# Delta rule of a two-layer block: lower weight halves of the z product on GpSimd, one half-turn's preparation moved into the inversion, one attention tile moved into the last turn

## The chip, the core and the metric

One core of a Trainium2 chip. The metric is device time in microseconds (us). Before the change the kernel took 2542.52 us (median of three runs, 2541.48 to 2542.91).

## The reference

The reference is a two-layer network followed by a third block. Only that third block matters here: eight heads of a gated delta rule over 512 tokens in chunks of 128, beside a dilated window attention.

```
proj = h @ w_in                       # q, k, v, z of the delta rule, then the attention's parts
o_a  = gated_delta_rule(q, k, v, g, beta)
y_a  = rms_norm_2(o_a, dn_norm_w) * silu(za)
y_a  = y_a @ w_proj_a
...
t_inv = triangular_solve(eye + lmat, eye)      # per chunk and head
v_new = u_c - w_c @ state
o_c   = q_c @ state + a_c @ v_new
state = state * gl + k_c^T @ v_new
```

## The kernel before, in words

Every matrix product is made of three float32 matmuls: a weight tile (128 columns of outputs, 1024 numbers a partition) is split into an upper half `w_hi`, which ScalarE writes (L341), and a lower half `w_lo` = raw - upper, which VectorE writes (L399) or, where a product asks for it, GpSimd (L384, `Flow.pool`). TensorE then multiplies upper by upper, upper by lower, and lower by upper (L489). A piece is one k-block of a tile: three matmuls of 512 columns. A tile has eight pieces. The raw tiles come two ahead by SyncE's DMA queue; raw, upper and lower have two buffers each, so the halves of tile i + 2 wait for the matmuls of tile i.

`delta_rule` (L2888) makes one block of instructions for all engines. It works on eight half-turns (four chunks of 128 tokens, two groups of four heads, called G). Its stages:

1. the triangular matrices of all half-turns (`low`), sent out to DRAM in blocks of 32;
2. the preparation of half-turn 0 (`begin`: turned values and keys, attention decays, `grow`, queries);
3. `solve`: VectorE inverts all blocks of 32 at once, in 31 steps of two instructions (L3246, L3250). Beside it TensorE runs the z product (`flow`, seven tiles `dz`, one PSUM accumulator `dr_acc`), whose results ScalarE copies to `s_z` (L540);
4. the inverted blocks go to DRAM (GpSimd's queue, L3114) and come back in place (L2975, half of the first group by ScalarE's queue, the rest by GpSimd's); ScalarE masks them into `dr_xt` (L3179), VectorE turns them (L3296) and masks a part (L3299);
5. the turns: for each half-turn m, TensorE's `product5`, `change5`, `product6`, `change6` (L3342) finish the inverse, while the half-turn before reads and updates the state (`old_state`, `new_values`, `read_out`, `update`) and the preparation of half-turn m runs in between. One more turn, the drain, finishes half-turn 7.

The order on each engine is not found by a planner at run time: `in_order` yields pieces with lengths, `slots` gives times to the pieces of `flow`, and `merged` sorts both into one list that every engine follows. The times only set the order. Every engine works its own list strictly in that order, with semaphore waits.

After it comes another block (L4092): `NormedReadout` (L3790) takes the root mean square norm of the eight heads' outputs in two batches of four, multiplies by silu(z), and splits the result into upper and lower halves (`s_o_hi` on ScalarE, `s_o_lo` on VectorE). Beside it run two products: `dp0`, the first attention group (six tiles of `da0`), and then `pa`, which takes the halves that the readout makes. One buffer `no_roots` holds the roots of a batch, so the second batch's roots (ScalarE, two Ln and one Exp) wait until the first batch has been multiplied.

Of the kernel before, what the change touches and what calls it, by code (L numbers as in the profile page):

```python
# [7 lines left out]
ALU = mybir.AluOpType  # L8
# [208 lines left out]
class Flow:  # L217
# [156 lines left out]
    def pool(self, pool):  # L374
# [11 lines left out]
        for i in range(self.given, self.n + self.then):  # L386
            split(i)

# [1180 lines left out]
def recurrence_and_mix(K, A, h_hi, h_lo, q, v, z, y_mlp, weights, x, g, nxt):  # L1569

    nc = K.nc
    with ExitStack() as c:
# [39 lines left out]
        with K.block() as block:  # L1612
# [7 lines left out]
            @block.gpsimd  # L1620
            def _(pool):
                flow.pool(pool)
                flow_g.pool(pool)
# [764 lines left out]
def layer1(K, nc, A, x, col, mods, scale2, od, y_hi, y_lo):  # L2388

    with ExitStack() as odd:  # L2390
# [13 lines left out]
        with ExitStack() as c:  # L2404
# [45 lines left out]
            with K.block() as block:  # L2450
# [12 lines left out]
                @block.gpsimd  # L2463
                def _(pool):
                    for f in (f1, f2, f3):
                        f.pool(pool)
# [421 lines left out]
def delta_rule(K, qkv, by_token, spare, cst, joins, make_flow):  # L2888
# [9 lines left out]
    with ExitStack() as c:  # L2898
# [25 lines left out]
        flow = make_flow(c, [c.enter_context(nc.psum_tensor("dr_acc", [P, LAT], F32))])  # L2924
# [5 lines left out]
        def by_group(names):  # L2930
# [9 lines left out]
            "vt_full values_in old_full v_new v_full v_out o_full o_out up_full state_in")  # L2940

# [35 lines left out]
        def in_order(own_pieces):  # L2977
# [45 lines left out]
            for step in range(BLOCK - 1):  # L3023
                at("solve", 0, step)
                yield 0.7
            for m in range(HALVES + 1):
# [10 lines left out]
                if m > 0:  # L3037
# [10 lines left out]
                if m > 0:  # L3048
# [5 lines left out]
                if m > 0:  # L3054
# [5 lines left out]
                if m > 0:  # L3060
# [4 lines left out]
                if m > 0:  # L3065
# [15 lines left out]
                if m > 0:  # L3081
# [8 lines left out]
        found = ends[3 * HALVES + 5 + BLOCK - 1]  # L3090
        flow.low_turns = [4] * flow.n
        with_low, with_begin, with_solve = 2, 5, 37
        real = flow.n * flow.kt
        slots = (even(with_low, 3.0, made_low) + even(with_begin, made_low, begun)
                 + even(with_solve, begun, found - 0.7)
                 + even(real - with_low - with_begin - with_solve, found - 0.6, found - 0.1)
                 + even(flow.slots - real, found + 0.5, found + 10))
        order = merged([end - length for end, length in zip(ends, lengths)], slots)
        with K.block() as block:
            @block.sync  # L3100
            def _(sp):
                weave([], flow.sp(sp))

            @block.gpsimd
            def _(pool):
                half = HALVES * GH // 2
                for e in range(2):
# [3 lines left out]
                                   out_blocks[heads].rearrange("g b i j -> (g b) i j")).then_inc(gathered, 16)  # L3111
                pool.wait_ge(solved, 2 * (BLOCK - 1))
                for heads, signal in ((first, spilled0), (others, spilled1)):
                    pool.dma_start(in_blocks[heads].rearrange("g b i j -> (g b) i j"),  # L3114
                                   b_out[heads.start * NB:heads.stop * NB]).then_inc(signal, 16)
                pool.wait_ge(spilled0, 16)
                put_back(pool, first, range(NB // 2, NB), returned0)
                pool.wait_ge(spilled1, 16)
                put_back(pool, others, range(NB), returned1)

            @block.scalar
            def _(act):
# [75 lines left out]
                def out(G, s):  # L3198
# [5 lines left out]
                                       "values_out": values_out, "out": out}), flow.act(act))  # L3204

            @block.vector
            def _(dve):
# [115 lines left out]
                def new_state(G, s):  # L3323
                    dve.wait_ge(up_full[G], s + 1)
                    dve.wait_ge(state_in[G], s + 1)
                    for h in range(GH):
# [9 lines left out]
                      flow.dve(dve))  # L3336

            @block.tensor
            def _(pe):
# [38 lines left out]
                def values_turn(G, s):  # L3378
                    if s or G:
# [7 lines left out]
                def attn_decays(G, s):  # L3387
                    pe.wait_ge(after_in[G], TURNS + s + 1)
                    if s or G:
# [14 lines left out]
                def keys_turn(G, s):  # L3404
                    if s or G:
# [9 lines left out]
                def product5(G, s):  # L3415
                    pe.wait_ge(part_in[G], 2 * s + 1)
                    pe.wait_ge(x_in[G], s + 1)
                    if s or G:
                        pe.wait_ge(kend_in[1 - G], earlier(G, s))
                    else:  # L3420
                        pe.wait_ge(low_exp[0], TURNS)
                    each_head(bank[G][0], lambda h: part[:, G, hc(h)], lambda h: X[:, G, hc(h)], p5_full[G])

                def change5(G, s):
# [7 lines left out]
                    else:  # L3432
                        pe.wait_ge(lowt_out[G], TURNS)
                        pe.wait_ge(low_made[G], TURNS)
                    each_head(bank[G][1], lambda h: XT[:, G, hc(h)], lambda h: XL[:, G, hc(h)], x5_full[G])
# [38 lines left out]
                def update(G, s):  # L3474
                    pe.wait_ge(kend_in[G], s + 1)
                    if s * NG + G + 1 < HALVES:
# [8 lines left out]
                                       "read_out": read_out, "update": update}), flow.pe(pe))  # L3485
# [304 lines left out]
class NormedReadout:  # L3790
# [4 lines left out]
    TIMES = (0.3, 1.2, 2.1, 3.0, 4.0, 4.9, 5.8, 6.7, 8.5, 9.5, 10.5, 12.5, 14, 15.5, 17, 18.5, 19.5, 24, 25, 27, 28.5,  # L3795
             30, 31.5, 33, 34.5)

    def __init__(self, K, c, o, z, weights, hi, lo):
# [3 lines left out]
        self.roots = c.enter_context(nc.sbuf_tensor("no_roots", [P, Q, LAT], F32))  # L3802
# [8 lines left out]
    def act(self, act):  # L3811
        nc, Q = self.nc, self.Q

        def root(b):
            act.wait_ge(self.total, (b + 1) * Q)
            if b:
# [547 lines left out]
```

## Time and profile before

| | before |
|---|---|
| median of three runs | 2542.52 us |
| the profiled execution | 2543.22 us, of which its span 2541.4 us |
| TensorE busy in the span | 2437.8 us (96%) |
| VectorE, ScalarE, GpSimd busy | 1614.9, 989.0, 184.7 us |
| delta rule block | from 1938 to 2115 us of the span |
| readout block | from 2115 to 2202 us of the span |

Times in the rows are microseconds from the start of the span. PE is TensorE, DVE VectorE, ACT ScalarE, POOL GpSimd, SP SyncE; a q behind the name is the engine's sequencer, which issues DMAs. The number in square brackets at a row's end is how long the engine stood idle just before, and what ended it.

### The profile page before, as it was taken

To read this page: it belongs to the slowest core of one execution; us is meant where nothing else is said; L and a number is where in the kernel's file an instruction comes from. 1 tells how busy PE (TensorE), PEld (TensorE's weight loads), DVE (VectorE), ACT (ScalarE), POOL (GpSimd) and SP (SyncE) were. 2 spreads that over 40 slices of the span, in tenths; PEclk is the share of its full clock that TensorE was granted. 3 is DMA by queue.
4 is the path that set the end of the run, shared out by engine and by line. 5 is a ranking of instruction groups with operands and counts; after the bars stand their busy time and mean duration, and the time that the engine had idled before them with its cause. 6 is when DMAs were issued, how large, how long until landed. Compare 5 with 4: busy or idle time off the path is not lost. (4 is left out here: it accounts for less than half of the span.)

```text
span 2541.4 us, 35350 instructions
## 1 busy us (share of the span) xinstructions
PE 2437.8 (96%) x14241; PEld 2066.7 (81%) x14241; DVE 1614.9 (64%) x2653; ACT 989.0 (39%) x1376; POOL 184.7 (7%) x201
## 2 busy tenths in 40 slices
PE   8998999999999999999999999999999899989998
PEld 3887788888888888885667998997778797777787
DVE  5887697666677676634444774764796676344744
ACT  5225565432211222235544331333454245244633
POOL 0110011000000000001100000000251000000000
PEclk9999999999999999999999999999999999999999
DMA  7650011323344333221103444432222201212232
GB/s 263 199 175 26 18 34 51 116 76 99 98 143 135 98 100 109 89 79 41 42 1 108 129 141 138 130 117 77 85 81 69 63 2 57 93 54 71 82 101 91
DMA packets 69621, 233.96 MB, mean 92 GB/s; under 512 B 12001, under 2 KB 16609, under 8 KB 68946
## 3 DMA queue, kind: packets, MB, share of 16 engines
q1 hardware_dynamic: 48706, 173.17, 21.2%
q0 software_dynamic: 15984, 57.94, 7.2%
q8 instruction: 113, 1.85, 0.3%
q10 hardware_dynamic: 4768, 0.59, 0.1%
q14 instruction: 50, 0.41, 0.1%
HBM read 227.74 MB, written 3.15 MB: 91 GB/s over the span
## 5 line engine op out<-in xcount | busy, mean ns | idle before, releaser
L399 DVE TENSOR_TENSOR w_lo<-w_raw,w_hi 128x1024 fp32r<-128x1024 f32 (+2 forms) x253 | 323.1, 1277 | 317.9 <-ACT w_hi L341 316.4
L341 ACT ACTIVATE w_hi<-w_raw 128x1024 fp32r<-128x1024 f32 (+4 forms) x284 | 298.1, 1050 | 252.4 <-PE late_acc L489 89.9
L489 PE MATMUL mid_acc<-mid_h_hi,w_hi 128*128 128x258 f32 x832 | 279.4, 336 | 1.5 <-DVE mid_od_fq L657 1.0
L489 PE MATMUL mid_acc<-mid_h_hi,w_lo 128*128 128x258 f32 x832 | 279.0, 335 | 0.0
L489 PE MATMUL mid_acc<-mid_h_lo,w_hi 128*128 128x258 f32 x832 | 277.1, 333 | 0.0
L489 PE MATMUL late_acc<-late_h_hi,w_hi 128*128 128x258 f32 x704 | 199.2, 283 | 0.0
L489 PE MATMUL late_acc<-late_h_hi,w_lo 128*128 128x258 f32 x704 | 198.4, 282 | 0.0
L489 PE MATMUL late_acc<-late_h_lo,w_hi 128*128 128x258 f32 x704 | 197.7, 281 | 0.0
L489 PEld LDWEIGHTS mid_acc<-mid_h_hi,w_hi 128*128 128x128 f32 x832 | 157.3, 189 | 19.3 <-issue 2.4
L489 PEld LDWEIGHTS mid_acc<-mid_h_lo,w_hi 128*128 128x128 f32 x832 | 157.5, 189 | 18.6 <-issue 1.2
L489 PEld LDWEIGHTS mid_acc<-mid_h_hi,w_lo 128*128 128x128 f32 x832 | 156.8, 189 | 16.1
L489 PEld LDWEIGHTS late_acc<-late_h_lo,w_hi 128*128 128x128 f32 x704 | 133.6, 190 | 0.5 <-issue 0.5
L489 PEld LDWEIGHTS late_acc<-late_h_hi,w_hi 128*128 128x128 f32 x704 | 133.1, 189 | 0.5 <-issue 0.5
L489 PEld LDWEIGHTS late_acc<-late_h_hi,w_lo 128*128 128x128 f32 x704 | 132.7, 188 | 0.0
L489 PE MATMUL mid_acc<-mid_y_hi,w_hi 128*128 128x256 f32 (+1 forms) x384 | 129.3, 337 | 0.7 <-DVE w_lo L399 0.4
L489 PE MATMUL mid_acc<-mid_y_hi,w_lo 128*128 128x256 f32 (+1 forms) x384 | 128.6, 335 | 0.0
L489 PE MATMUL mid_acc<-mid_y_lo,w_hi 128*128 128x256 f32 (+1 forms) x384 | 128.5, 335 | 0.0
L133 DVE CUSTOM_DVE_ANT_0 mid_scratch<-mid_side_raw,mid_rows 128x1024 f32<-128x1024 f32 x96 | 117.4, 1223 | 1.7
L489 PE MATMUL dq_acc<-s_h_hi,w_hi 128*128 128x512 f32 x208 | 88.7, 427 | 5.5 <-DVE s_h_lo L2623 4.2
L489 PE MATMUL qvz_acc<-ev_h_hi,w_hi 128*128 128x256 f32 (+1 forms) x256 | 87.1, 340 | 0.0
L489 PE MATMUL qvz_acc<-ev_h_lo,w_hi 128*128 128x256 f32 (+1 forms) x256 | 86.9, 339 | 0.0
L489 PE MATMUL qvz_acc<-ev_h_hi,w_lo 128*128 128x256 f32 (+1 forms) x256 | 86.0, 336 | 0.0
(559 smaller groups left out, 5922.4 us busy)
## 6 DMA issues: line engine op xcount, KB each, us to landing
w_raw<-in_up SPq DMA_DIRECT2D x88, 512.0 KB, 3.5
mid_side_raw<-in_ada_t POOLq DMA_DIRECT2D x48, 512.0 KB, 3.8
w_raw<-in_down SPq DMA_DIRECT2D x32, 704.0 KB, 4.1
qvz_side_raw<-in_ada_t POOLq DMA_DIRECT2D x32, 512.0 KB, 4.1
w_raw<-in_dn_qkv SPq DMA_DIRECT2D x26, 512.0 KB, 3.5
late_side_raw<-in_ada_t POOLq DMA_DIRECT2D x24, 512.0 KB, 4.2
w_raw<-in_da SPq DMA_DIRECT2D x18, 512.0 KB, 3.5
w_raw<-in_ev_qvz SPq DMA_DIRECT2D x16, 512.0 KB, 4.2
```

The source lines that it names most:

```text
L133: nc.vector.tensor_tensor_reduce(out=self.scratch, in0=self.raw[:, j, :], in1=self.rows[:, m, :], scale=1.0, scalar=0.0, op0=ALU.mult, op1 ...
L341: nc.scalar.activation(K.whi[:, g % 2, 0:width], K.raw[:, g % 2, 0:width], ACT.Copy).then_inc(K.hi_done, 1)
L399: nc.vector.tensor_tensor(K.wlo[:, g % 2, 0:width], K.raw[:, g % 2, 0:width], K.whi[:, g % 2, 0:width].bitcast(F32), ALU.subtract).then_in ...
L489: last = nc.tensor.matmul(self.acc[i % len(self.acc)][:, at:at + width], left[:, j, cols], right[k][:, moving:moving + width], start=((i, ...
```

## The change

- The z product has `low_on_pool`: its lower halves, and that of the first attention tile behind it, go from VectorE to GpSimd. They stand in GpSimd's list between the DMAs of the inversion (the `yield` in `Flow.pool` makes that possible; two other places only follow that form).
- The z product gets a second accumulator, the bank `bank[1][0]`, which is free until the turns.
- The preparation of half-turn 1 moves from turn 1 into the 31 steps of the inversion (TensorE and ScalarE) and to just behind them (VectorE).
- 50 of the 56 pieces of the z product now stand ahead of the first turn; six stand inside it, in three pairs.
- The first of the six tiles of `da0` becomes a product of its own, `following`, with its eight pieces in the drain. `dp0` keeps five tiles.
- `NormedReadout` gets a second roots buffer (a free part of `qkv`), so that the second batch's Ln and Exp come right behind the first; its list has 21 entries in place of 25.

```diff
@@ Flow.pool
         for i in range(self.given, self.n + self.then):
             split(i)
+            yield
@@ delta_rule
-        flow = make_flow(c, [c.enter_context(nc.psum_tensor("dr_acc", [P, LAT], F32))])
+        acc = [c.enter_context(nc.psum_tensor("dr_acc", [P, LAT], F32))[:, :], bank[1][0]]
+        flow = make_flow(c, acc, low_on_pool=True)
+        def take_next(act, f, i):
+            act.wait_ge(old_full[0], TURNS)
+            act.wait_ge(f.mm_done, i + 1)
+            f.took(nc.scalar.activation(next_out, f.out(i), ACT.Copy), i)
+        following = make_next(c, acc, [(0, take_next)], flow, low_on_pool=True)
@@ in_order
             for step in range(BLOCK - 1):
                 at("solve", 0, step)
-                yield 0.7
+                if step == 8:
+                    at("values_turn", 1)
+                    at("attn_decays", 1)
+                    at("attn_exp", 1)
+                if step == 13:
+                    at("grow_decays", 1)
+                    at("grow_exp", 1)
+                if step == 18:
+                    at("keys_turn", 1)
+                    at("queries", 1)
+                yield 0.9
+            at("values", 1)
+            at("mask_attn", 1)
+            at("keys", 1)
+            at("weigh_attn", 1)
+            at("weigh_queries", 1)
+            yield 9.0
...
-                if m > 0:
+                if m > 1:
                     at("values_turn", m)
...
-        with_low, with_begin, with_solve = 2, 5, 37
+        with_low, with_begin, with_solve, first_turn = 2, 5, 34, (1.0, 2.0, 4.5, 5.5, 7.5, 8.5)
...
+        last = [drain + t for t in (1.2, 2.5, 4.0, 6.2, 8.0, 10.2, 10.6, 11.0)]
@@ delta_rule, GpSimd
+                lower_halves = flow.pool(pool)
+                next(lower_halves)
                 for e in range(2):
                     pool.wait_ge(exported[e], 16 * NB)
...
+                for _ in range(4):
+                    next(lower_halves)
                 pool.wait_ge(solved, 2 * (BLOCK - 1))
...
+                next(lower_halves)
                 pool.wait_ge(spilled0, 16)
                 put_back(pool, first, range(NB // 2, NB), returned0)
                 pool.wait_ge(spilled1, 16)
                 put_back(pool, others, range(NB), returned1)
+                weave([], lower_halves)
+                weave([], following.pool(pool))
@@ NormedReadout
-        self.roots = c.enter_context(nc.sbuf_tensor("no_roots", [P, Q, LAT], F32))
+        self.roots = [c.enter_context(nc.sbuf_tensor("no_roots", [P, Q, LAT], F32))[:, :, :], roots]
...
             if n == 4:
                 root(0)
-            if 12 <= n < 16:
+            if n == 11:
+                root(1)
+            if 12 <= n < 20:
                 upper(n - 12)
-            if n == 17:
-                root(1)
-            if 20 <= n < 24:
-                upper(n - 16)
```

First place: GpSimd's list in the delta rule block. `w_lo` is a lower half, the DMAs from `dr_xt` send the inverted blocks out, and those to `dr_lowt` bring them back. Before:

```order
L3110 DMA dr_part<-dr_out_blocks 64x1024 x2
L3114 DMA dr_in_blocks<-dr_xt 32x1024
L3114 DMA dr_in_blocks<-dr_xt 96x1024
L2975 DMA dr_lowt<-dr_in_blocks 32x8x32 x2
L2975 DMA dr_lowt<-dr_in_blocks 32x24x32 x4
```

and now:

```order
L384 TENSOR_TENSOR w_lo<-w_raw,w_hi 128x1024
L3146 DMA dr_part<-dr_out_blocks 64x1024 x2
L384 TENSOR_TENSOR w_lo<-w_raw,w_hi 128x1024 x4
L3152 DMA dr_in_blocks<-dr_xt 32x1024
L3152 DMA dr_in_blocks<-dr_xt 96x1024
L384 TENSOR_TENSOR w_lo<-w_raw,w_hi 128x1024
L2987 DMA dr_lowt<-dr_in_blocks 32x8x32 x2
L2987 DMA dr_lowt<-dr_in_blocks 32x24x32 x4
L384 TENSOR_TENSOR w_lo<-w_raw,w_hi 128x1024 x2
```

Five lower halves now stand ahead of the DMAs that send the inverse out, and a sixth between these and the DMAs that bring it back.

Second place: ScalarE's list in the readout block, from the first batch's roots on. `s_qkv<-dp_acc` copies a finished tile of `dp0`, `w_hi` is an upper half, `s_o_hi` the upper half of a head. Before:

```order
L3825 ACTIVATE no_roots<-no_roots 128x2048
L540 ACTIVATE s_qkv<-dp_acc 128x512
L341 ACTIVATE w_hi<-w_raw 128x1024
L3829 ACTIVATE s_o_hi<-s_qkv 128x512
L540 ACTIVATE s_qkv<-dp_acc 128x512
L341 ACTIVATE w_hi<-w_raw 128x1024
L3829 ACTIVATE s_o_hi<-s_qkv 128x512 x3
L540 ACTIVATE s_qkv<-dp_acc 128x512
L341 ACTIVATE w_hi<-w_raw 128x1024
```

and now:

```order
L3868 ACTIVATE no_roots<-no_roots 128x2048
L541 ACTIVATE s_qkv<-dp_acc 128x512
L341 ACTIVATE w_hi<-w_raw 128x1024
L3865 ACTIVATE s_qkv<-no_ps,eps 128x1024 x2
L3868 ACTIVATE s_qkv<-s_qkv 128x2048
L3872 ACTIVATE s_o_hi<-s_qkv 128x512
L541 ACTIVATE s_qkv<-dp_acc 128x512
L341 ACTIVATE w_hi<-w_raw 128x1024
L3872 ACTIVATE s_o_hi<-s_qkv 128x512 x4
L541 ACTIVATE s_qkv<-dp_acc 128x512
L3872 ACTIVATE s_o_hi<-s_qkv 128x512
L341 ACTIVATE w_hi<-w_raw 128x1024
```

The second batch's Ln and Exp now stand ahead of the second `w_hi` of this piece, and the third `w_hi` stands behind the upper halves of six heads in place of four.

Third place: VectorE's list in the readout block, from the seventh head (the norm L3912, the product with silu(z) L3917, the head's lower half L3921) to the products' lower halves:

```order
L3912 SCALAR_TENSOR_TENSOR s_qkv<-s_qkv,cols 128x512
L3917 TENSOR_TENSOR s_qkv<-s_qkv,s_z 128x512
L3921 TENSOR_TENSOR s_o_lo<-s_qkv,s_o_hi 128x512
L400 TENSOR_TENSOR w_lo<-w_raw,w_hi 128x1024
L3912 SCALAR_TENSOR_TENSOR s_qkv<-s_qkv,cols 128x512
L3917 TENSOR_TENSOR s_qkv<-s_qkv,s_z 128x512
L3921 TENSOR_TENSOR s_o_lo<-s_qkv,s_o_hi 128x512 x3
L400 TENSOR_TENSOR w_lo<-w_raw,w_hi 128x1024 x9
```

The first `w_lo` here is that of the fifth and last tile of `dp0`; it stands behind seven heads' norms, where the `w_lo` of the fifth tile before stood behind six.

## Rows read from the trace of the kernel before

**Rows 1.** The page's head: the profiled execution's span.
```profile
span 2541.4 us, 35350 instructions
```
**Rows 2.** Timeline of PE, first matmul of two z tiles (start, us, engine, line, operation).
```profile
1972.42 0.47 PE L489 MATMUL dr_acc<-s_h_hi,w_hi 128*128 128x512 f32 x1 [0.78 <-ACT s_z L540]
...
1978.92 0.47 PE L489 MATMUL dr_acc<-s_h_hi,w_hi 128*128 128x512 f32 x1 [0.78 <-ACT s_z L540]
```
**Rows 3.** Timeline of ACT, one upper half of the z product.
```profile
1978.67 1.05 ACT L341 ACTIVATE w_hi<-w_raw 128x1024 fp32r<-128x1024 f32 x1
```
**Rows 4.** Timeline of DVE, first step of the inversion and one lower half inside it.
```profile
1972.18 0.18 DVE L3246 TENSOR_TENSOR dr_x<-dr_xt,dr_part 128x31 f32<-128x31 f32 x1
...
1974.87 1.22 DVE L399 TENSOR_TENSOR w_lo<-w_raw,w_hi 128x1024 fp32r<-128x1024 f32 x1
```
**Rows 5.** Timeline of POOL, sending the inverse out and bringing it back.
```profile
1999.87 1.02 POOL L3114 DMA_DIRECT2D dr_in_blocks<-dr_xt  x2 [30.63 <-DVE dr_xt L3250]
2002.33 1.21 POOL L2975 DMA_DIRECT2D dr_lowt<-dr_in_blocks  x2 [1.45 <-DMA dr_in_blocks<-dr_xt]
```
**Rows 6.** DMA issues from 1990 to 2020: size, median us from issue to landing.
```profile
dr_lowt<-dr_in_blocks POOLq DMA_DIRECT2D x2, 32.0 KB, 3.1
```
**Rows 7.** Timeline of ACT: its share of bringing back, and the mask behind it.
```profile
2004.27 0.98 ACTq L2975 DMA_DIRECT2D dr_lowt<-dr_in_blocks  x2
...
2006.64 1.28 ACT L3179 ACTIVATE dr_xt<-dr_lowt,rstd 128x128 f32<-128x128 f32 x4 [0.92 <-DMA dr_lowt<-dr_in_blocks]
```
**Rows 8.** Timeline of DVE, the last operand of the first turn.
```profile
2008.59 0.65 DVE L3299 TENSOR_TENSOR dr_part<-dr_lowt,rstd 128x512 f32<-128x512 f32 x1
```
**Rows 9.** Timeline of PE, the first turn and the starts of the next two.
```profile
2010.48 1.05 PE L3342 MATMUL dr_bank<-dr_x,dr_part 128*128 128x128 f32 x8
2012.22 1.16 PE L3342 MATMUL dr_bank<-dr_low,dr_xt 128*128 128x128 f32 x8 [0.69 <-ACT dr_low L3187]
...
2019.29 1.88 PE L3342 MATMUL dr_bank<-dr_x,dr_part 128*128 128x128 f32 x8 [2.05 <-DVE dr_part L3299]
...
2033.51 1.16 PE L3342 MATMUL dr_bank<-dr_x,dr_part 128*128 128x128 f32 x8
```
**Rows 10.** Busy time by stretch: PE, PEld, DVE, ACT, POOL, then PEclk (granted clock).
```profile
2019.50:2022.50 3.00, 3.00 (x16) 3.00 (x16) 0.00 (x0) 0.60 (x1) 0.00 (x0) 0.50 0.00 0
```
**Rows 11.** Timeline of POOL from 1888, two instructions beside VectorE; then one beside little.
```profile
1888.99 3.42 POOL L2741 TENSOR_TENSOR s_qkv<-s_qkv,dq_roots 128x512 f32<-128x512 f32 x2
...
434.75 2.36 POOL L384 TENSOR_TENSOR w_lo<-w_raw,w_hi 128x1024 fp32r<-128x1024 f32 x1 [14.49 <-ACT w_hi L341]
```
**Rows 12.** Timeline of DVE beside the first of these.
```profile
1891.19 2.30 DVE L399 TENSOR_TENSOR w_lo<-w_raw,w_hi 128x1024 fp32r<-128x1024 f32 x1
```
**Rows 13.** Timeline of PE, the drain and the next block's first matmul.
```profile
2110.51 1.13 PE L3342 MATMUL dr_bank<-s_qkv,dr_xt 128*128 128x128 f32 x8 [1.31 <-DVE s_qkv L3287]
2112.32 0.49 PE L3468 MATMUL dr_bank<-s_qkv,dr_state 128*128 128x128 f32 x2 [0.69 <-ACT s_qkv L3196]
...
2115.31 0.47 PE L489 MATMUL dp_acc<-s_h_hi,w_hi 128*128 128x512 f32 x1 [0.94 <-PEq L3099]
```
**Rows 14.** Timeline of PE, the readout: the last sum of squares, and the start of `pa`.
```profile
2130.44 1.02 PE L3851 MATMUL no_ps<-no_sq,ones 128*128 128x512 f32 x2
...
2157.67 0.50 PE L489 MATMUL dp_acc<-s_o_hi,w_hi 128*128 128x512 f32 x1 [0.99 <-DVE w_lo L399]
```
**Rows 15.** Timeline of ACT, the first batch's roots and the copy of the second `dp0` tile.
```profile
2124.51 2.12 ACT L3822 ACTIVATE no_roots<-no_ps,eps 128x1024 f32<-128x1024 f32 x2
2126.66 1.92 ACT L3825 ACTIVATE no_roots<-no_roots 128x2048 f32<-128x2048 f32 x1
...
2134.24 0.60 ACT L540 ACTIVATE s_qkv<-dp_acc 128x512 f32<-128x512 f32 x1 [0.93 <-PE dp_acc L489]
```
**Rows 16.** Timeline of DVE, the norm of one head and of the next.
```profile
2136.96 0.74 DVE L3871 SCALAR_TENSOR_TENSOR s_qkv<-s_qkv,cols,no_roots 128x512 f32<-128x512 f32 x1
...
2138.95 0.75 DVE L3871 SCALAR_TENSOR_TENSOR s_qkv<-s_qkv,cols,no_roots 128x512 f32<-128x512 f32 x1
```

More of the change, by code:

```diff
@@ L1621, in _ @@
             def _(pool):
-                flow.pool(pool)
-                flow_g.pool(pool)
+                weave([], flow.pool(pool))
+                weave([], flow_g.pool(pool))
             @block.scalar
@@ L2465, in _ @@
                     for f in (f1, f2, f3):
-                        f.pool(pool)
+                        weave([], f.pool(pool))
                 @block.scalar
@@ L3090, in delta_rule @@
         found = ends[3 * HALVES + 5 + BLOCK - 1]
+        back = ends[3 * HALVES + 5 + BLOCK]
+        turn_pieces = (len(ends) - 3 * HALVES - 6 - BLOCK) // (HALVES + 1)
+        drain = ends[-1 - turn_pieces]
         flow.low_turns = [4] * flow.n
-        with_low, with_begin, with_solve = 2, 5, 37
+        with_low, with_begin, with_solve, first_turn = 2, 5, 34, (1.0, 2.0, 4.5, 5.5, 7.5, 8.5)
         real = flow.n * flow.kt
         slots = (even(with_low, 3.0, made_low) + even(with_begin, made_low, begun)
[L3095 to L3098, printed above, removed]
+                 + even(with_solve, begun, found - 0.2)
+                 + even(real - with_low - with_begin - with_solve - len(first_turn), found + 0.1, back - 0.1)
+                 + [back + t for t in first_turn] + even(flow.slots - real, back + 9.5, back + 16))
+        last = [drain + t for t in (1.2, 2.5, 4.0, 6.2, 8.0, 10.2, 10.6, 11.0)]
+        order = merged([end - length for end, length in zip(ends, lengths)], slots,
+                       last + even(following.slots - len(last), ends[-1], ends[-1] + 1))
         with K.block() as block:
@@ L3102, in _ @@
                 weave([], flow.sp(sp))
+                weave([], following.sp(sp))
             @block.gpsimd
@@ L4065, in flow_of_h, with make @@
         def flow_of_h(name, w, n, on_act, on_dve, nxt, extra=""):
-            def make(c, acc):
-                return Flow(K, c, name, w, n, DT, h_hi, h_lo, 0, LAT, on_act, on_dve, nxt, extra, acc=acc)
+            def make(c, acc, take=None, after=None, low_on_pool=False):
+                return Flow(K, c, name, w, n, DT, h_hi, h_lo, 0, LAT, on_act if take is None else take, on_dve, nxt, extra,
+                            acc=acc, after=after, low_on_pool=low_on_pool)
             return make
@@ L4082, in second @@
             with ExitStack() as c:
-                r = NormedReadout(K, c, o, z, col("dn_norm"), o_hi, o_lo)
+                r = NormedReadout(K, c, o, z, col("dn_norm"), o_hi, o_lo, qkv[:, 20:24, :])
                 acc = [c.enter_context(nc.psum_tensor(f"dp0_acc{j}", [P, LAT], F32)) for j in range(2)]
-                f1 = Flow(K, c, "dp0", A["da0"], 6, DT, h_hi, h_lo, 0, LAT, copy_out(K, groups[0], ACT.Copy), [],
+                f1 = Flow(K, c, "dp0", A["da0"][P:, :], 5, DT, h_hi, h_lo, 0, LAT, copy_out(K, groups[0][:, 1:, :], ACT.Copy), [],
                           (A["proj_a"], DT), acc=acc, then=2)
```

58 lines of the change are left out of this document (30 added, 28 removed).

## Prediction, made before the changed kernel was timed

> **What bounds the kernel now.** I read the busy shares first (TensorE 96%), so only TensorE's idle stretches and its slow clock can be won back. Then I went along its timeline from the inversion to the readout and noted each wait. All sums are against the profiled execution: 2543.22 us, a span of 2541.4 [rows 1] and 1.8 around it. It lies 0.7 above the median of the three runs.
>
> Beside the inversion, TensorE streams the z product. A tile comes every 6.50 us, and 0.78 of that is the wait until ScalarE has emptied the one accumulator [rows 2]; the reader sees it at six tiles, 4.7 us in all. VectorE's inversion runs from 1972.18 [rows 4] to its release of GpSimd at 1999.87 [rows 5]. The inverse then makes a trip through DRAM and arrives at 2006.64 [rows 7]; the first turn's last operand is ready at 2008.59 + 0.65 = 2009.24 [rows 8]; the turn starts at 2010.48 only because TensorE is still in the z product [rows 9]. The first turn has two waits of 0.69 (the second, before the group at 2016.09, reads like the first) and one of 2.05 [rows 9]. Right behind it the granted clock is 0.50, the lower of its two levels, 1.2 GHz: TensorE had sat 2.05 us, and the stretch is at least 3.0 us long [rows 10], so it costs some 1.6. The drain has waits of 1.31 and 0.69 and a block change of 0.94 [rows 13]; the readout has 0.99 before `pa` [rows 14]. Together that is about 13 us, the most that the change could win.
>
> **Part 1, the inversion.** VectorE loses four lower halves from inside it: 4 x 1.14 = 4.6 us (1.22 each [rows 4], less an overlap of 0.08 with the next). But GpSimd now makes the same halves at the same time. What that does is in the trace, in another stage. Beside two GpSimd instructions of half the size, which took 3.42 us together [rows 11], VectorE's lower half took 2.30 in place of 1.22 [rows 12]; GpSimd itself took 1.71 each where a full-size half beside little takes 2.36, so 1.18 for half of it [rows 11]. Both slow each other, by about 1.9 and 1.45. A full-size half would so last 3.4 us, and a VectorE that streams without a pause would lose 3.4 x 0.47 = 1.6 in it. The inversion's instructions are short, with gaps between dependent steps (62 in 27.4 - 4.6 us, 0.37 each), so I take two thirds: 1.1 each, 4.4 in all; bounds 0 (the gaps absorb it) and 1.6. So the inversion ends where it ended, within 0.3 us (bounds 4.6 earlier, 1.8 later).
>
> The Trainium skill says it harder: by "SBUF — State Buffer", section "Who interferes with whom", a VectorE instruction with two SBUF inputs and a GpSimd instruction that reads SBUF contend for one lock that the first to start holds for its whole instruction. By that, the sum would be 4.9 us worse; the rows above have both in progress together, so I keep their price for the forecast and carry the rule as a rival.
>
> **Part 2, TensorE beside the inversion.** The second accumulator removes the 0.78 waits; the chain for the next lower half (copy 0.6, upper half 1.05 [rows 3], GpSimd 3.4) is 5.1 us against a tile of 5.6 (6.50 - 0.78, less a start-up of some 0.1), so TensorE hardly waits on it. It takes on half-turn 1's preparation: three groups of eight matmuls and two of four transposes, about 0.9 and 0.45 each by the group's 1.05 with its overlap [rows 9], 3.6 us. From the end of z tile 0 at 1971.6, tiles 1 to 5 end at 1971.6 + 5 x 5.6 + 3.6 = 2003.2, then two pieces. This stretch ends earlier, but the first turn no longer waits for it.
>
> **Part 3, the way back of the inverse.** GpSimd sends it out at 1999.9 to 2000.9 as before, but then stands in the sixth lower half (2.4 to 2.9 us) until 2003.5 before it may issue its share of the way back, which it began at 2002.33 [rows 5]. The second of these DMAs is issued 0.6 later and lands 3.1 after that [rows 6]: 2007.2, against 2006.64. ScalarE's share, behind the copy of tile 5 (2003.3), starts about a us before the 2004.27 of [rows 7] and is no longer the last. With mask, turn and part as before, and 0.3 more for the part beside GpSimd's next half, the first turn starts at 2007.2 - 6.64 + 2009.24 - 2000 + 0.3 = 2010.1: 0.4 earlier (bounds 2007.9 if the inversion ends early, 2010.5). TensorE sits some 4.8 us before it.
>
> **Part 4, the first two turns.** The first took 8.8 us, 2010.48 to 2019.29 [rows 9]. Its three pairs of pieces are 6 x 0.7 = 4.2 us; they cover 1.4 of waits and about 0.5 more, so 2.3 are added. After a 4.8 us pause I expect the clock as in [rows 10], for about 3.4 us; that adds 1.5 (bounds 0 and 3). So 12.6. The second took 14.2 (to 2033.51). It loses the 3.6 of preparation and the slow clock's 1.6, and waits that the preparation covered come back, about 1.0: 10.0 (bounds 9.9 and 11.6 with the slow clock again). The third turn starts at 2010.1 + 12.6 + 10.0 = 2032.7, **0.8 earlier**.
>
> **Part 5, the drain.** Eight pieces, 5.6 us. Three stand in a wait of 1.31 and take 2.1: 0.6 later (the group issues in less than it lasts). Two stand in the wait of 0.69 and take 1.4: 0.5 later. Three stand behind everything: 2.1, then a copy that another one was waiting for anyway. The next block starts **3.0 later** (bounds 2.6 and 3.4).
>
> **Part 6, the readout.** Counted from its first matmul [rows 13]. The sums end at 2130.44 + 1.02 - 2115.31 = 16.2 [rows 14]. ScalarE now makes the second roots at once, 2.1 + 1.9 [rows 15], until 20.3; a head's upper half, a copy and the upper half of `dp0`'s fourth tile end at 22.4, where that ended at 20.5. VectorE stands at that tile's lower half until 23.5, and only then goes on with the third head. A head takes 2.0 us [rows 16]. The upper half of the fifth tile stands on ScalarE behind head six's, which exists at 23.5 + 7.5 = 31.0, so it ends at 32.6; its lower half stands on VectorE behind head seven, at 33.5, and ends at 34.7. TensorE has finished the fourth tile by 29.9: the second tile ended at 2134.1 - 2115.3 = 18.8 [rows 15], and two more take 5.5 each. It **sits 4.8 us**, a new stall, and then I expect the slow clock again, 1.6 (bounds 0 and 3). `pa` starts at 34.7 + 5.6 + 1.6 = 41.9, where it started at 42.4 [rows 14]: **0.5 won** of the 5.6 us of work taken out. Behind this point nothing is changed and TensorE is the bound, so the shift stays to the end.
>
> Smaller edits cost nothing: the copy of the extra tile and its halves lie in idle time of ScalarE and GpSimd in the drain, and the new list order in the other `Flow.pool` callers is the same.
>
> **Sum:** -0.8 + 3.0 - 0.5 = +1.7. The profiled execution would be 2544.9; the runs lie 0.7 below it, so I forecast **2544.2 us**, no change that counts: a measurement of this kernel tells about 0.2%, 5.1 us, from no change.
>
> **Rivals.**
> - *No stall in the readout (faster).* If the fifth tile's halves come in time, `pa` starts at 29.9 + 5.6 = 35.5 and 6.9 are won in place of 0.5: 2537.8. For it: ScalarE and VectorE are each idle for a third of this stage. Against it: both lists are fixed, and each link of the chain has its row. Chance 0.15.
> - *The inversion gets its 4.6 us (faster).* If the short instructions are not slowed, the first turn starts at 2007.9, held by the sixth half and tile 5, and with less slow clock the third starts at about 2029.5: 2544.2 - 3.2 = 2541.0. Against it: [rows 12]. Chance 0.14; with the first rival (a third of that case) 2534.6.
> - *GpSimd holds VectorE off for whole instructions (slower).* Each of the four halves then costs the inversion its full 2.36 [rows 11]: 9.4 for the 4.6 removed. It ends 4.9 later, nothing covers that, 2549.1. It decides from a loss of 1.6 each on. [rows 12] speaks against it: VectorE's lower half ended within GpSimd's two. Chance 0.09, and this is the case that the Trainium skill's page on SBUF, same section, states.
> - *The change does not take the preparation off the second turn*, since its waits come back whole: +3.6, 2547.8. Chance 0.05.
>
> **How the numbers follow.** My forecast has 0.57. Its own bounds are 2540 (no slow clock in turn or readout) and 2549 (both slow stretches double). The range must take in the first two rivals but not their sum, and the lock: 2537.0 to 2549.5 leaves out about 2 in 10. Faster by over 5.1 us (below 2537.4): half of the first rival with the second's overlap, and a little of the forecast's lower end, 0.15. Slower (above 2547.6): the lock, half of the fourth, and the forecast's upper end with both slow stretches long, 0.19. Within: 0.66.
>
> **What would show it.** Right: the inversion's steps stretch beside each `w_lo` of POOL and end near 2000; POOL issues the way back near 2003.5; TensorE idles 4 to 5 us before the first turn; the next block starts later than its predecessor would by 2 to 3 us; one wait of 4 to 5 us on DVE's `w_lo` before the last `dp0` tile, with the lower clock behind it. Wrong: an inversion of 23 us, or one of 32; no long wait in the readout; a `pa` that starts more than 5 us earlier or later than 2157.7.

## The result, and the profile after

The changed kernel takes **2551.90 us** (median of 7 runs, 2548.27 to 2555.37) against 2541.99 of the kernel before (7 runs beside it): ratio 1.004, 95% interval 1.003 to 1.005. So it is slower, and lies above the predicted range. Its profiled execution spans

```profile
span 2550.7 us, 35354 instructions
```

that is 9.3 more than before [rows 1]. The inversion, VectorE's timeline in the changed kernel (start, us, engine, line, operation):

```profile
1973.80 0.18 DVE L3287 TENSOR_TENSOR dr_x<-dr_xt,dr_part 128x31 f32<-128x31 f32 x1
...
1975.04 2.39 DVE L3291 TENSOR_TENSOR dr_xt<-dr_xt,dr_x 128x87 f32<-128x87 f32 x1
...
1982.22 2.62 DVE L3291 TENSOR_TENSOR dr_xt<-dr_xt,dr_x 128x220 f32<-128x220 f32 x1
1988.44 2.48 DVE L3287 TENSOR_TENSOR dr_x<-dr_xt,dr_part 128x255 f32<-128x255 f32 x1
1990.96 0.42 DVE L3291 TENSOR_TENSOR dr_xt<-dr_xt,dr_x 128x255 f32<-128x255 f32 x1
...
2005.45 0.21 DVE L3291 TENSOR_TENSOR dr_xt<-dr_xt,dr_x 128x31 f32<-128x31 f32 x1
```

and GpSimd's beside it:

```profile
1974.93 2.39 POOL L384 TENSOR_TENSOR w_lo<-w_raw,w_hi 128x1024 fp32r<-128x1024 f32 x1 [6.99 <-ACT w_hi L341]
1982.21 2.38 POOL L384 TENSOR_TENSOR w_lo<-w_raw,w_hi 128x1024 fp32r<-128x1024 f32 x1 [4.89 <-ACT w_hi L341]
...
2005.96 1.06 POOL L3152 DMA_DIRECT2D dr_in_blocks<-dr_xt  x2 [8.64 <-DVE dr_xt L3291]
2007.03 2.36 POOL L384 TENSOR_TENSOR w_lo<-w_raw,w_hi 128x1024 fp32r<-128x1024 f32 x1
2009.33 4.03 POOL L2987 DMA_DIRECT2D dr_lowt<-dr_in_blocks  x6
```

For each of the four halves there is one step of the inversion (the fourth, at 1995.07, is not printed) that begins within 0.4 us of it and takes 2.4 to 2.6 us; the next step after the one at 1988.44, of the same size (255), takes 0.42. GpSimd is hardly slowed: 2.36 beside little [rows 11], 2.38 to 2.54 here. VectorE's loss shows as busy time, not as idle time with a releaser, since the wait lies inside the instruction's row. The inversion lasts 31.86 us, from 1973.80 to 2005.66; before, from the first step of [rows 4] to 1999.57, it was 27.39.

The first turns, on PE, ScalarE's read of the returned inverse, and the granted clock (PEclk, third number from the end):

```profile
2009.44 0.80 PE L490 MATMUL dr_acc<-s_h_hi,w_hi 128*128 128x512 f32 x1 [5.30 <-POOL w_lo L384]
2016.74 2.08 PE L3383 MATMUL dr_bank<-dr_x,dr_part 128*128 128x128 f32 x8 [4.37 <-DVE dr_part L3340]
...
2030.11 1.16 PE L3383 MATMUL dr_bank<-dr_x,dr_part 128*128 128x128 f32 x8 [2.04 <-DVE dr_part L3340]
...
2040.18 1.06 PE L3383 MATMUL dr_bank<-dr_x,dr_part 128*128 128x128 f32 x8
```

```profile
2014.09 1.28 ACT L3220 ACTIVATE dr_xt<-dr_lowt,rstd 128x128 f32<-128x128 f32 x4 [8.37 <-DMA dr_lowt<-dr_in_blocks]
```

```profile
2010.00:2015.00 5.00, 2.37 (x6) 1.32 (x4) 0.00 (x0) 0.91 (x4) 4.99 (x6) 0.50 0.74 202
2015.00:2020.00 5.00, 3.26 (x12) 2.98 (x13) 1.98 (x3) 0.96 (x3) 0.72 (x1) 0.50 0.33 105
```

These answer to [rows 7, 9, 10]: TensorE waits 5.30 for the sixth half, which stands behind the sending of the inverse, then 4.37 for the turn's last operand, and has the lower clock for all of these 10 us. The drain and the readout, on PE, and the clock in the last `dp0` tile:

```profile
2124.90 0.47 PE L490 MATMUL dp_acc<-s_h_hi,w_hi 128*128 128x512 f32 x1 [1.00 <-PEq L3132]
...
2159.49 0.80 PE L490 MATMUL dp_acc<-s_h_hi,w_hi 128*128 128x512 f32 x1 [4.83 <-DVE w_lo L400]
...
2168.70 0.47 PE L490 MATMUL dp_acc<-s_o_hi,w_hi 128*128 128x512 f32 x1 [0.73 <-issue]
```

```profile
2161.40:2163.40 2.00, 2.00 (x6) 1.63 (x5) 1.68 (x4) 1.52 (x3) 0.00 (x0) 0.50 0.36 139
```

To compare kernels I cut each profiled execution at five events: S, the inversion's first step; T1 and T3, the first matmul of the first and third turn; N, the next block's first; C, ScalarE's copy of `pa`'s first tile; then the end. S itself lies anywhere from 1966.56 to 1973.80 in the profiled executions; in the changed kernel and in `e2` below, whose programs are the same as far as the readout, it is 1973.80 and 1970.14. So the place of S in one execution says little, and the stretches behind it are what I compare.

| kernel | S to T1 | T1 to T3 | T3 to N | N to C | C to end | median us |
|---|---|---|---|---|---|---|
| before | 38.30 | 23.03 | 81.80 | 48.13 | 377.96 | 2541.99 |
| changed | 42.94 | 23.44 | 84.72 | 49.56 | 376.24 | 2551.90 |
| difference | +4.64 | +0.41 | +2.92 | +1.43 | -1.72 | +9.91 |

The five differences are 7.7; with S, 1.62 later, they make the 9.3 of the spans.

### The profile page after: what moved, and what is told of

It is laid out like the page before. It is cut to its first block and busy times, and to the rows that moved or that the text cites. A ratio compares the mean times of both kernels' runs of the same rounds, so it can differ in the third digit from the quotient of the medians.

```text
span 2550.7 us, 35354 instructions
## 1 busy us (share of the span) xinstructions
PE 2439.7 (96%) x14241; PEld 2068.9 (81%) x14241; DVE 1614.7 (63%) x2645; ACT 988.6 (39%) x1376; POOL 204.2 (8%) x209
## 5 line engine op out<-in xcount | busy, mean ns | idle before, releaser
L400 DVE TENSOR_TENSOR w_lo<-w_raw,w_hi 128x1024 fp32r<-128x1024 f32 (+2 forms) x245 | 313.2, 1278 | 316.7 <-ACT w_hi L341 315.2
L384 POOL TENSOR_TENSOR w_lo<-w_raw,w_hi 128x1024 fp32r<-128x1024 f32 (+3 forms) x39 | 75.2, 1928 | 537.6 <-ACT w_hi L341 537.6
```

What stands on the lines that cost most here:

```text
L384: nc.gpsimd.tensor_tensor(K.wlo[:, g % 2, 0:width], K.raw[:, g % 2, 0:width], K.whi[:, g % 2, 0:width].bitcast(F32), ALU.subtract).then_in ...
L400: nc.vector.tensor_tensor(K.wlo[:, g % 2, 0:width], K.raw[:, g % 2, 0:width], K.whi[:, g % 2, 0:width].bitcast(F32), ALU.subtract).then_in ...
```

## The experiments

The theory: each GpSimd half holds one step of the inversion for the whole instruction, so that 2.1 us are lost, where I had 1.1. The rivals: the moved preparation lengthens the inversion; or the readout is the main loss. All times below stand against the kernel before run beside them (2541.6 to 2542.6).

**e1: the halves back on VectorE.**

```diff
-        flow = make_flow(c, acc, low_on_pool=True)
+        flow = make_flow(c, acc)
...
-                for _ in range(4):
-                    next(lower_halves)
```

> The changed kernel, but the z product's lower halves are VectorE's again, four of them inside the inversion and the sixth right behind it; the moved preparation of half-turn 1, the two accumulators, the pieces in the turns and the drain and the new readout stay. Theory (each GpSimd half holds one VectorE instruction of the inversion for its whole length, 2.1 us lost each, and the sixth half delays the way back by 1.3 us): the inversion, first to last step, is 27 to 28 us in place of 31.9, no VectorE step takes over 0.5 us, the first turn starts 5 to 7 us earlier, the run is 2544.5 to 2547, so 5 to 7 us faster than the changed kernel. Rival (the inversion grew because half-turn 1's preparation and its copies now run beside it, GpSimd's halves only showing up there): the inversion stays at 30 us or more and the time within 1.5 us of the changed kernel's 2551.9.

Measured: 2545.96 us, ratio 1.0012 (1.0003 to 1.0021). The inversion takes 27.41 us, with the preparation still beside it, so that rival falls. S to T1 is 38.97, 4.0 less than in the changed kernel, not the 5 to 7 expected: from VectorE's last step to the turn it is 11.6 us (11.1 in the changed kernel), though the sixth half no longer stands in GpSimd's way. ScalarE's read of the inverse starts 8.91 us after the last step, where it was 8.43 in the changed kernel. T3 to N (84.74) and N to C (49.30) are those of the changed kernel.

**e2: the readout's due times; e3: both.**

```diff
-    TIMES = (..., 12.5, 14, 15.5, 17, 18.5, 20, 21.5, 23, 24.5, 26)
+    TIMES = (..., 12.5, 14, 15.5, 17, 23, 24.5, 29.5, 30.5, 31.5, 32.5)
```

> The changed kernel with ten other due times of the readout: the fifth dp0 tile's halves stand behind the second head on ScalarE and VectorE, and pa's first ones behind the sixth head. Theory (the 4.8 us that TensorE waits before the last dp0 tile, and the lower clock behind it, come from these fixed lists alone): no wait over 1.5 us before that tile, pa starts 5.5 to 6.5 us earlier, 2545.5 to 2547. Rival (the readout is held by the heads themselves, so that the wait moves to pa's first tile): pa's first tile takes 4 us longer, the time is within 2 us of 2551.9.

Measured: 2546.92, ratio 1.0021 (1.0009 to 1.0033). N to C falls from 49.56 to 44.08, and `pa` starts 5.5 us earlier after N, as the theory has it. But a wait of 3.11 is now ahead of `pa`, for which the profile names no releaser:

```profile
2160.15 0.47 PE L490 MATMUL dp_acc<-s_o_hi,w_hi 128*128 128x512 f32 x1 [3.11 <-issue]
```

> Both edits, VectorE's lower halves and the readout's due times, in the changed kernel. If both theories hold and the parts lie one behind the other, they add up: 11 to 13 us off 2551.9, 2539 to 2541, so 1 to 3 us faster than the kernel before. If the readout's wait only absorbs what comes late from the turns, or the other way round: 2545 or more.

Measured: 2542.15, ratio 0.9999 (0.9990 to 1.0008), 1 to 3 us above the expected; S to T1 38.73, N to C 45.40. The two losses add up within the intervals (5.9 and 5.0 us each, 9.8 together), and without both the change is worth nothing against the kernel before.

**e4: only the halves moved, in the kernel before.** Five of them go to GpSimd; the rest of the kernel, with its one accumulator, stays.

```diff
+        for i in range(self.given, self.n + self.then if self.low_on_pool else self.pool_until + 1):
             split(i)
...
+                weave([], lower_halves)
                 pool.wait_ge(solved, 2 * (BLOCK - 1))
```

> The kernel before, with nothing changed but that GpSimd makes five of the z product's lower halves (one ahead of the inversion, four beside it); the sixth stays on VectorE. Theory (whole instructions held, 2.36 lost for each 1.14 taken off VectorE): the inversion takes 31 to 32 us in place of 27.4, four of VectorE's steps take 2.4 to 2.6 us; the first turn had 1.2 us of cover by the z product, so 2.5 to 3.5 us slower than before, 2544.5 to 2545.5, and 1.5 more where the clock is lower after the wait. Rival by my forecast (1.1 us lost per half): inversion 27.4, time as before within 1 us. Third (nothing lost): inversion 23 us, time lower by up to 2.

Measured: 2546.51, ratio 1.0013 (1.0004 to 1.0022), above the expected 2545.5 but within the 1.5 more for a lower clock, which the first turn does have; inversion 31.83 us; S to T1 41.41, 3.1 more than before. Two of the four long steps on DVE:

```profile
1978.55 2.47 DVE L3252 TENSOR_TENSOR dr_x<-dr_xt,dr_part 128x220 f32<-128x220 f32 x1
1985.03 2.50 DVE L3252 TENSOR_TENSOR dr_x<-dr_xt,dr_part 128x255 f32<-128x255 f32 x1
```

The same loss in a kernel where nothing else is changed: my 1.1 per half is out.

**e5 to e7: the way back, and the pieces in the first turn**, all on e3. e5 has the first of these edits (`first_back` waits until the first half-turns' transfers have landed; SyncE waits for them too, ahead of its last weight load), e6 the second, e7 both.

```diff
+                first_back(pool)
                 put_back(pool, others, range(NB), returned1)
...
-        with_low, with_begin, with_solve, first_turn = 2, 5, 34, (1.0, 2.0, 4.5, 5.5, 7.5, 8.5)
+        with_low, with_begin, with_solve, first_turn = 2, 5, 34, ()
```

> The kernel of e3_both (2542.15 us), in which the last weight load of the z product's queue and GpSimd's four transfers for the later half-turns wait until the first half-turns' transfers have landed. In e3_both ScalarE's first read of the inverse starts 8.7 us after VectorE's last step, in the kernel before 7.1. Theory (the transfers of the way back share the DMA engines with those that now start at the same time): 8.7 becomes 7.2 or less, the first turn starts 1.5 us earlier, 2540.5 to 2541. Rival (the length comes from the issue on GpSimd and ScalarE, not from shared engines): 8.7 stays within 0.4, the time within 0.5 us.

Measured: 2539.23, ratio 0.9993 (0.9984 to 1.0002), 1.3 below the expected. ScalarE's read starts 6.27 us after VectorE's last step (1996.39) in place of 8.68 in e3 (1997.38):

```profile
2002.66 1.28 ACT L3223 ACTIVATE dr_xt<-dr_lowt,rstd 128x128 f32<-128x128 f32 x4 [0.96 <-DMA dr_lowt<-dr_in_blocks]
```

ScalarE's two transfers of the way back take the same 0.81 us to issue in both, but 3.1 us (median) from issue to landing in e3 and 1.9 here; GpSimd's share takes 2.1 in both. So what made the way back long in e1 and e3 was the transfers in flight beside ScalarE's share, not the issue. Which of the two delayed transfers did it isn't separated. S to T1 is 2.4 shorter than in e3, where 1.5 was expected; in the run's time the difference is within both intervals.

> The kernel of e3_both, with the six z pieces that stand inside the first turn put back ahead of it, where TensorE waits 5.5 us for the inverse. Theory of the prediction's part 4 (they add 2.3 us net to the turn, and the long wait ahead of it costs 1.5 us of lower clock): the wait falls to under 2 us, the first turn from 12.4 us to 9 or less, 2.5 to 4 us faster, 2538 to 2539.7. Rival (the turn's pace is set by VectorE and ScalarE, the pieces stand in waits): the first turn stays over 11.5 us, the time within 1 us of 2542.15.

Measured: 2539.28, ratio 0.9988 (0.9979 to 0.9998). On PE:

```profile
2010.01 1.16 PE L3378 MATMUL dr_bank<-dr_x,dr_part 128*128 128x128 f32 x8 [1.79 <-DVE dr_part L3335]
...
2018.93 1.16 PE L3378 MATMUL dr_bank<-dr_x,dr_part 128*128 128x128 f32 x8 [2.04 <-DVE dr_part L3335]
```

The time is as expected. The wait ahead of the turn falls from 5.50 to 1.79, the turn from 12.44 to 8.92, and the granted clock is 1.00 throughout; in e3 it is 0.50 in the first 3.2 us of the turn. Part 4's mechanism holds.

> e5_way_back_alone and e6_pieces_ahead together. If both theories hold and the gain of the way back is not covered by the pieces now ahead of the turn: 2536.5 to 2538.5, faster than the kernel before by 0.2%. If the six pieces (4.2 us) now end later than the operands come: as e6_pieces_ahead alone.

Measured: 2537.79, ratio 0.9983 (0.9974 to 0.9992). As expected. There is no wait ahead of the turn any more; TensorE's z pieces end last, and the second turn has a stretch at the lower clock.

**e8: the inverse in PSUM.** GpSimd's halves stay where the change put them. Two PSUM banks are empty during the inversion.

```diff
-                    nc.vector.tensor_tensor(product, b_out[:, 0:j + 1, j]...
+                    nc.vector.tensor_tensor(product, b_ps[:, 0:j + 1, j]...
...
+                    if j == BLOCK - 2:
+                        dve.wait_ge(solved, 2 * j + 2)
+                        nc.vector.tensor_copy(b_out, b_ps).then_inc(solved, 1)
```

> The changed kernel, GpSimd's halves in place, but the inverse is built up in PSUM (two banks that stand empty then) and copied to SBUF by VectorE at the end; so each of the inversion's instructions has one operand in SBUF and one in PSUM. Theory (an instruction of VectorE with two SBUF inputs and one of GpSimd that reads SBUF shut each other out for a whole instruction, as the Trainium skill has it in SBUF - State Buffer, section Who interferes with whom; one SBUF input doesn't): no step of VectorE beside GpSimd's halves takes over 0.6 us, the inversion with its 1.1 us copy takes 24 to 28.5 us in place of 31.9 (the steps may each be a little longer with PSUM), 2 to 6 us faster than 2551.9. Rival (GpSimd's half holds VectorE off wherever its operands lie): steps of 2.4 us are still there, inversion with copy 33 us or more, 2553 or more.

Measured: 2543.17, ratio 1.0006 (0.9997 to 1.0014), 8.7 below the changed kernel and so more than the expected 2 to 6; the stretches of the two profiled executions differ by 6.1, of which 5.6 is S to T1. GpSimd and VectorE:

```profile
1976.45 2.38 POOL L384 TENSOR_TENSOR w_lo<-w_raw,w_hi 128x1024 fp32r<-128x1024 f32 x1 [4.87 <-ACT w_hi L341]
...
1994.62 2.39 POOL L384 TENSOR_TENSOR w_lo<-w_raw,w_hi 128x1024 fp32r<-128x1024 f32 x1 [0.44 <-ACT w_hi L341]
```

```profile
1976.62 0.41 DVE L3286 TENSOR_TENSOR dr_x<-dr_pair,dr_part 128x247 f32<-128x247 f32 x1
1977.07 0.42 DVE L3290 TENSOR_TENSOR dr_pair<-dr_pair,dr_x 128x247 f32<-128x247 f32 x1
...
1991.61 1.23 DVE L3294 COPY dr_xt<-dr_pair 128x1024 f32<-128x1024 f32 x1
...
1995.14 2.42 DVE L3313 SCALAR_TENSOR_TENSOR s_qkv<-s_qkv,dr_grow 128x512 f32<-128x512 f32 x1
```

Beside a half that lasts as long as ever, the steps run at full length: the 62 take 23.50 us, 24.77 with the copy. A step costs no more with an operand in PSUM. The last row, two inputs in SBUF, again stands for 2.42 beside the sixth half. L3286 still reads one operand from SBUF and writes its result there, and is not held; so for these instructions the condition is the second SBUF input. The Trainium skill states the same in "SBUF — State Buffer", section "Who interferes with whom": a VectorE instruction with two SBUF inputs contends with a GpSimd instruction that reads SBUF. The trace agrees, with 0.42 against 2.4 to 2.6.

Other forms of instruction are held too. In the kernel before, one with a single tensor input and a number per partition, all in SBUF, takes 0.48 while GpSimd is idle and 1.26 beside GpSimd, and ends 0.28 after it (VectorE, then GpSimd):

```profile
1886.66 0.48 DVE L2711 TENSOR_SCALAR dq_conv<-dq_src,cols 128x512 f32<-128x512 f32 x1
...
1893.42 1.26 DVE L2711 TENSOR_SCALAR dq_conv<-dq_src,cols 128x512 f32<-128x512 f32 x1
```

```profile
1892.38 2.02 POOL L2736 TENSOR_TENSOR dq_sq<-s_qkv 128x512 f32<-128x512 f32 x1
```

No experiment here takes that case apart.

The 23.50 also price the parts. A GpSimd half costs the inversion in SBUF (31.86 - 23.50)/4 = 2.09 us; a VectorE half (27.41 - 23.50)/4 = 0.98.

**e12: e4 with the inverse in PSUM.**

> The kernel of e4_before_pool_halves (the kernel before with five lower halves on GpSimd, 2546.5 us) with the inverse built up in PSUM and copied at the end. The inversion with its copy should take 24.7 us in place of 31.9. Theory (in the kernel before, with one accumulator, TensorE is in the z product until 2010.5 whatever VectorE does): the first turn starts when the z product ends, so nothing is gained over the kernel before, 2541 to 2543, 4 us faster than e4_before_pool_halves. Rival (the inverse's path still sets the turn): 2538 to 2540.

Measured: 2540.29, ratio 0.9994 (0.9986 to 1.0003), between the theory's range and the rival's. The inversion with its copy ends 24.76 us after S, 2.6 sooner than before, and S to T1 is 38.30, to the hundredth that of the kernel before: TensorE goes from the z product into the turn without a wait. What VectorE wins is hidden there. The other four stretches, too, are those of the kernel before to 0.1 us, so the 2.3 us between the medians do not come from them; the interval of the ratio holds 1.

**e9 to e11: the parts together.** e9 is e8 with the readout's due times of e2, the two edits of e7 and the sixth half behind GpSimd's share of the way back; e10 issues ScalarE's share ahead of a copy and puts four z pieces into the waits of the first turn; e11 swaps `pa`'s accumulators.

```diff
-                        if G == 0:
-                            act.wait_ge(spilled0, 16)
-                            put_back(act, first, range(NB // 2), returned_by_act)
...
+            at("send_back", 0)
             yield 9.0
...
+                f2.acc, f2.flipped = f2.acc[::-1], 1
```

> The kernel of e8_inverse_in_psum with the three edits of e7_alone_and_ahead's chain that do not depend on who makes the halves (the readout's due times, the six pieces ahead of the turn, the later half-turns' transfers and the last weight load behind the first return), and GpSimd's sixth half behind its share of the way back. If the parts add up: readout 4.5 and turn with way back 4.4 off 2543.2, 2533 to 2536. If TensorE's z product, with all its pieces ahead of the turn, is what the turn waits for (it would end near 2004 where the operands could be there by 2002), one or two of these microseconds are missing: 2535 to 2537, and no wait stands ahead of the first turn.

Measured: 2537.96, ratio 0.9979 (0.9970 to 0.9988), less than hoped. No wait stands ahead of the turn, but one of 1.61 for the sixth half stands ahead of the last z tile; the second turn has the lower clock. The stretches tell which part is missing: against e8, N to C is 5.3 shorter (4.5 expected) and T1 to T3 2.6, but S to T1 is 0.2 longer, so that turn and way back give 2.4 of 4.4; and C to end is 1.9 longer, which the last section takes up.

> e9_psum_and_rest, with ScalarE's two transfers of the way back issued ahead of its copy of z tile 5, and four z pieces in the first turn, one in each wait of 0.69 and two in the wait of 2.05 ahead of the second turn. Theory (the operands come about 2 us sooner, and pieces cost nothing where they stand in a wait of their own size): the first turn starts 2 us earlier and lasts 9.5 us or less, 1 to 2.5 us faster than e9_psum_and_rest. Rival (the way back is set by GpSimd's share and the copy of the rows on ScalarE): start within 0.5 us, time within 0.5 us or worse by what the pieces add, up to 1.5.

Measured: 2535.10, ratio 0.9966 (0.9953 to 0.9979), 2.9 below e9, but by another way: S to T1 is 37.27 after 37.54, so the early issue won 0.3, not 2. The last z tile now waits 2.90 for the sixth half, and the turn starts when its pieces end. The turn with its four pieces lasts 9.26, and T1 to T3 falls from 20.51 to 19.33, the wait ahead of the second turn from 2.04 to 0.65.

> e10_back_sent_early, with the two accumulators of pa the other way round. With five dp0 tiles in place of six the last dp0 tile and pa's first one fall on the same accumulator; the 3.1 us that TensorE waits ahead of pa in e2_readout_order and e7_alone_and_ahead would be ScalarE's late copy of that tile. If so: no wait over 0.8 us ahead of pa, 2 to 3 us faster than e10_back_sent_early. If the wait is for the first heads or pa's weights: it stays at 2.5 us or more, time within 0.7 us.

Measured: **2530.92 us, ratio 0.9948 (0.9936 to 0.9960)**, faster than both kernels and 4.2 below e10, where 2 to 3 was expected. N to C falls from 44.06 to 40.70 and no wait of over 0.4 us stands ahead of `pa`. ScalarE's copies of the last `dp0` tile and of `pa`'s first:

```profile
2145.17 0.58 ACT L543 ACTIVATE s_qkv<-dp_acc 128x512 f32<-128x512 f32 x1
2148.21 0.60 ACT L543 ACTIVATE s_qkv<-dp_acc 128x512 f32<-128x512 f32 x1 [1.51 <-PE dp_acc L492]
```

The first comes late, as in e2, but nobody waits for it now. So the 3.1 us "issue" was the shared accumulator, which an odd number of `dp0` tiles brings.

## Why the prediction was wrong

The forecast was +1.7 us, and the five stretches came to +7.7. Of the 6.0 between them the inversion is 4.5, the way back 0.6, the first two turns 0.8, the drain -0.1, the readout 1.9, and what lies behind it -1.7. What the medians add to that, 2.2, is not traced; the place of S alone differs by 1.6 in these two executions.

**Part 1 failed: "1.1 each, 4.4 in all".** It measured 2.09 each, 8.4 in all, against 0.98 for each half taken off VectorE; the inversion ends 4.47 later, not within 0.3. The misreading is in [rows 11, 12]: VectorE's lower half of 2.30 beside two GpSimd instructions was taken for two instructions in progress together, each slowed. It begins at 1891.19; GpSimd's second ends at 1888.99 + 3.42 = 1892.41; so 1.22 of the 2.30 lie beside GpSimd and 1.08 behind it, a little less than the 1.22 that such a half takes by itself [rows 4]. That is a full wait and then full speed. The half ends at 1893.49, 1.08 after GpSimd's two, so "VectorE's lower half ended within GpSimd's two" was read wrongly as well, and the row fitted the rival that I used it against. GpSimd's 1.71 each are turns too: VectorE's instruction before the half,

```profile
1889.62 1.65 DVE L2715 SCALAR_TENSOR_TENSOR dq_conv<-dq_src,cols,dq_conv 128x512 f32<-128x512 f32 x1
```

ends at 1891.27, and from there GpSimd's second needs 1.14, near the 1.29 that is the shortest of its line's sixteen. The rival (chance 0.09) put the inversion 4.9 later and the time at 2549.1.

**Part 2 held, but for its last tile.** The 0.78 waits are gone, and e12 shows that the z product did hide the inversion before. The 1.24 us of that cover are lost with the change, as forecast. Tile 6 waited 5.30 for its half; that is off the path, since behind its two pieces TensorE waits 4.37 more for the turn's operand.

**Part 3 was too small, and named only one of two causes.** The sixth half delays GpSimd's share by 0.9 (issued 3.67 after the last step, before 2.76), and its transfers land in 3.9 us where it was 3.1 [rows 6]; ScalarE's read comes 8.43 after the last step, where it was 7.07 [rows 7]: 1.4 longer, predicted 0.6. But without that half the read is no sooner (8.91 in e1, 8.68 in e3). Transfers that now coincide are the part that I had not counted: e5 takes 2.4 off a way back without the sixth half. From the last step to the turn's last operand it is 1.41 longer. With the inversion and the lost cover: 4.47 + 1.41 - 1.24 = 4.64, the first column of the table.

**Part 4 held.** The first turn took 13.4 (predicted 12.6), the second 10.07 (10.0). The lower clock took 5.2 us of the turn, more than the 3.4 assumed. e6 shows what the pieces in the turn cost together with the clock: 3.5 us, of which 3.2 us at half the clock make some 1.6.

**Part 5 held:** 2.92 against 3.0, in every kernel with the eight pieces.

**Part 6 held in its wait (4.83, predicted 4.8; the tile starts 34.6 after N, predicted 34.7) and was mis-sized behind it.** The clock is at 0.50 until 2165.4, near 6 us and not 3.2, and `pa` waits 0.73 for an accumulator that I had not seen to be shared: `pa` starts 43.8 after N, not 41.9. e2 and e11 show that 8.9 us of this stage were the order of two lists and the choice of an accumulator (49.56 to 40.70). In e11 `pa` starts 35.1 after N, where the first rival (no stall) had 35.5: what stood against that rival was the order of the lists and the accumulator, not the work.

"Behind this point nothing is changed" was right for the work, and still 1.72 us came back there (below).

## What to carry to other kernels

A VectorE instruction with two SBUF inputs and a GpSimd one that reads SBUF took turns by whole instructions here: 2.1 us lost per 2.4 us half, twice what the half cost on VectorE. With one input in PSUM the halves cost the steps nothing; what remains is the copy at the end, 1.27 of the 24.77. A long row of a short instruction can be a wait that shows as busy time: put its end beside the other engine's end before calling it a slowdown. When a chain gets shorter or a tile is taken out, look at what else was timed to it: the transfers that start together, the parity of the accumulators, the lists that fix an order.

## What was not expected of the hardware

The same wait is followed by different clocks. In the first attention block TensorE waits 2.94 us in the kernel before and 2.95 in the changed one, behind the same work; the stretches with the end of that wait and what follows, first before, then changed:

```profile
2220.00:2225.00 5.00, 4.47 (x17) 3.87 (x18) 3.15 (x6) 0.57 (x2) 0.00 (x0) 0.66 0.12 50
```

```profile
2231.00:2236.00 5.00, 4.45 (x28) 3.94 (x29) 3.17 (x6) 2.13 (x5) 0.00 (x0) 1.00 0.12 49
```

Granted clock 0.66 and 17 instructions against 1.00 and 28: that is the 1.7 us that the changed kernel got back. The split has a pattern: of the fourteen profiled executions five keep 1.00 behind this wait (the changed kernel, e1, e5, e7, e8), and just these five had over 6 us of lower clock at the last `dp0` tile or at the start of `pa`, long before; e3 had about half of that there, the other eight none. C to end is 376.2 to 376.5 in the five and 377.8 to 378.1 in the nine. Whether the one brings the other is not shown. The wait of 2.04 ahead of the second turn is likewise followed by the lower clock before [rows 10] and in e9, not in e6, and there no such pattern holds. So the length of a wait alone does not give its price.

In e10 and e11 VectorE's first part of the turn took 2.67 and 2.56 us in place of 0.65 [rows 8], while GpSimd issued four transfers (2.84 us); in e9 it also fell into such an issue and took 0.65. First e10, then e9, of each GpSimd and VectorE:

```profile
2002.64 2.84 POOL L2992 DMA_DIRECT2D dr_lowt<-dr_in_blocks  x4
...
2003.52 2.67 DVE L3357 TENSOR_TENSOR dr_part<-dr_lowt,rstd 128x512 f32<-128x512 f32 x1
```

```profile
2004.54 2.84 POOL L2992 DMA_DIRECT2D dr_lowt<-dr_in_blocks  x4 [1.35 <-DMA dr_lowt<-dr_in_blocks]
...
2005.98 0.65 DVE L3355 TENSOR_TENSOR dr_part<-dr_lowt,rstd 128x512 f32<-128x512 f32 x1
```

In e10 and e11 the row ends 0.7 us after the issue, near its own length, as if it had been held until then. There the issue comes straight behind a lower half; in e9 GpSimd had stood idle for 1.35 before it. Whether that is the cause is open. The turn does not start later for it: TensorE comes out of its z pieces only after this instruction has ended.
